# New places in the written-out order of the input projection of an mLSTM and attention encoder layer

## The chip, the cores and the metric

The kernel runs on one core of one Trainium2 chip. The metric is the device time of one execution in microseconds (us). The engines are TensorE (PE; its weight loads are PEld), VectorE (DVE), ScalarE (ACT), GpSimd (POOL) and SyncE (SP, which here only issues DMAs). They run side by side, each through its own list of instructions in a fixed order, and meet at semaphores.

## The reference

Each of two sequences (1024 and 512 tokens, 1536 rows in all, 1024 features) goes through one encoder layer:

```
h = rmsnorm(x) * norm_pre ;  p = h @ w_in          # 1024 x 9744 weights, float32
q_m,k_m,v_m,o_m,z_m,if_raw,q_a,k_a,v_a,z_a,g_m,g_a = split(p)
h_mem = mLSTM forward + mLSTM backward              # 4 heads of 256, chunks of 64
y_m = (h_mem * sigmoid(o_m) * silu(z_m)) @ w_mo
qa, ka = rope_2d(head_rms(q_a)), rope_2d(head_rms(k_a))   # 16 and 4 heads of 64
y_a = (softmax(qa ka^T / 8) v_a * silu(z_a)) @ w_ao
out = rmsnorm(x + (sigmoid(g_m)*y_m + sigmoid(g_a)*y_a) @ w_out) * norm_final
```

Everything is float32. Matrix products are made of three fast passes over values that are split into a high part and a low part (the rest that the high part lost): high by high, low by high, high by low.

## The kernel before

Four stages follow one another, with a barrier between: `project` (everything with `w_in`, and the rope of queries and keys), `attend`, `mlstm`, `finish`. The change touches `project` alone.

`project` makes h @ w_in in 38 **rounds** r: 2 passes p over 768 tokens each, with 19 groups of 512 columns each (9 with tokens on the partitions, 10 with features there). A round is a 2 by 2 block product done with 7 block products instead of 8 (Strassen's scheme in Winograd's form), named A11, A12, S2, S3, S1, A22, S4 = 0 to 6. Each of the 7 needs:

- on the token side, one of 7 blocks, transposed by TensorE ("flip", L1058), copied as high part by ScalarE ("act high", L947) and as low part by VectorE ("act low", L728). This is made once in a pass. Two PSUM banks take the flips in turn, so flip number f waits for the low part of flip f-2. A product of a pass's first round also waits for the low parts of its tokens;
- on the weight side, one of 7 blocks in float32. Four are sums of loaded ones: S3, S2, S1, A22, made by VectorE in this order ("rest", L753, L759, L761, L765; S1 and A22 in place). The high part is ScalarE's ("high", L960) and the low part GpSimd's (L623; VectorE's for S2 and A22, L769). Three buffers take the 7 blocks in turn;
- the result in one of two PSUM banks, read by "out" (ScalarE for A11, VectorE for the rest, L779 to L796). Product b+2 waits for out b: a late out holds TensorE.

For blocks that a sigmoid or SiLU goes over, ScalarE has "shape" (L971), and VectorE "gate product" (L803).

**The order is written out by hand.** `project_plan` (L172) gives each step a tick, with 7 ticks to a round and one to a product, so round r begins at tick 7r. Each engine's list is then sorted by tick. The ticks set nothing but the order on each engine; the waits set the times. A step waits for all that is ahead of it on its engine.

In the same list lie two guests. The **rope tiles** t = 0 to 11 (128 tokens each; 6 in each pass) have a base tick and a pace of about 1.1 (first six) or 1.25 ticks a unit: ScalarE's square and root, VectorE's and GpSimd's multiplies, GpSimd's "rope normalise" (L666), ScalarE's "rope high" (L1021 to L1023), VectorE's "rope low" in two parts (L913; L915, L916, L918), and then six groups of four transposes on TensorE ("rope transpose", L1109), each of which waits until the second part is complete (`doubled`), with their copies ("rope empty") and stores. The **second pass's tokens** are normalised during rounds 15, 16 and 17, and GpSimd makes the four token block sums of each ("sums", L632 to L640), which SP stores.

## Time and profile before

| | us |
|---|---|
| median of 3 executions | 2481.34 (2480.67 to 2481.47) |
| the profiled execution's own time | 2481.47 |
| its span, first to last instruction | 2479.4 |
| TensorE busy | 2293.3 (92%) |
| VectorE busy | 1598.3 (64%) |
| ScalarE busy | 1221.5 (49%) |
| GpSimd busy | 1143.1 (46%) |

`project` takes the first 1254.7 us of the span. Its first flip starts at 16.9 us, its first product at 26.0 us. An engine's busy share says how much it does; what holds TensorE is read from the waits ahead of single instructions. Where a row ends in brackets, these give the idle time of its engine just ahead of it and what released it.

### The profile page before, as it was taken

Reading aid. Unit: us, or ns where it says so; the run is one execution under the profiler, and the core shown is the slowest. Engines: PE = TensorE matmul, PEld = TensorE weight load, DVE = VectorE, ACT = ScalarE, POOL = GpSimd, SP = SyncE. Lnnn points to the kernel's source line nnn. Section 1 sums busy time; section 2 is a strip of 40 time slices with the busy share of each in tenths; the row PEclk is TensorE's granted clock in tenths of the full one; section 3 lists DMA queues with packets and bytes.
Section 4 is the critical chain, followed back from the end, with each engine's and each line's share of the span. In section 5 each row is a group of like instructions: output and inputs, shape, how many; then the busy total and the mean of one; then the engine's idle time right before and its main releaser. Section 6 shows DMA issues by size and latency. Waiting matters only on the chain. (4 is left out here: it accounts for less than half of the span.)

```text
span 2479.4 us, 38165 instructions
## 1 busy us (share of the span) xinstructions
PE 2293.3 (92%) x14261; PEld 2105.2 (85%) x14261; DVE 1598.3 (64%) x2159; ACT 1221.5 (49%) x1956; POOL 1143.1 (46%) x626
## 2 busy tenths in 40 slices
PE   5999999999999999999969998989689995999998
PEld 5999999999999999999957777777578884888887
DVE  5566786767657667776548887888588872113222
ACT  4234653455533564345437887878578762220121
POOL 1455555545345545655437777777400003443420
PEclk9999999999999999999989999999899997999999
DMA  3334444465634444444352322321245525663332
GB/s 129 120 117 150 132 156 150 140 215 180 223 120 137 138 133 148 151 155 159 115 178 86 94 92 82 94 71 33 61 149 165 160 78 186 221 208 99 126 120 85
DMA packets 203457, 331.88 MB, mean 134 GB/s; under 512 B 10288, under 2 KB 96144, under 8 KB 203280
## 3 DMA queue, kind: packets, MB, share of 16 engines
q1 hardware_dynamic: 177712, 275.57, 34.2%
q10 hardware_dynamic: 25568, 54.01, 5.8%
q8 instruction: 104, 1.70, 0.3%
q14 instruction: 73, 0.60, 0.1%
HBM read 223.18 MB, written 106.37 MB: 133 GB/s over the span
## 5 line engine op out<-in xcount | busy, mean ns | idle before, releaser
L623 POOL TENSOR_TENSOR a_w_lo<-a_raw,a_w_hi 128x1024 fp32r<-128x1024 f32 (+1 forms) x152 | 394.3, 2595 | 321.6 <-ACT a_w_hi L960 321.4
L1082 PE MATMUL a_acc<-a_w_hi,a_act_hi 128*128 128x256 f32 (+1 forms) x1512 | 435.1, 288 | 11.2 <-DVE a_stage L794 8.5
L1083 PE MATMUL a_acc<-a_w_lo,a_act_hi 128*128 128x256 f32 (+1 forms) x1512 | 430.6, 285 | 0.0
L1084 PE MATMUL a_acc<-a_w_hi,a_act_lo 128*128 128x256 f32 (+1 forms) x1512 | 430.5, 285 | 0.0
L1082 PE MATMUL a_acc<-a_act_hi,a_w_hi 128*128 128x384 f32 x1120 | 381.7, 341 | 16.4 <-DVE a_stage L794 12.1
L1084 PE MATMUL a_acc<-a_act_hi,a_w_lo 128*128 128x384 f32 x1120 | 376.0, 336 | 0.0
L1083 PE MATMUL a_acc<-a_act_lo,a_w_hi 128*128 128x384 f32 x1120 | 375.8, 336 | 0.0
L1783 POOL TENSOR_TENSOR t_prob<-t_prob,t_rsum 128x1024 f32<-128x1024 f32 (+1 forms) x192 | 308.2, 1609 | 126.0 <-DVE t_rsum L1803 126.0
L960 ACT ACTIVATE a_w_hi<-a_raw 128x1024 fp32r<-128x1024 f32 (+1 forms) x190 | 201.4, 1060 | 330.8 <-PE a_acc L1084 324.0
L1082 PEld LDWEIGHTS a_acc<-a_w_hi,a_act_hi 128*128 128x128 f32 x1512 | 292.3, 193 | 13.1 <-issue 9.6
L1083 PEld LDWEIGHTS a_acc<-a_w_lo,a_act_hi 128*128 128x128 f32 x1512 | 292.2, 193 | 0.0
L1084 PEld LDWEIGHTS a_acc<-a_w_hi,a_act_lo 128*128 128x128 f32 x1512 | 292.1, 193 | 0.0
L794 DVE TENSOR_TENSOR a_stage<-a_parts,a_acc 128x768 f32<-128x768 f32 (+2 forms) x152 | 144.2, 948 | 164.1 <-PE a_acc L1084 163.8
L1082 PEld LDWEIGHTS a_acc<-a_act_hi,a_w_hi 128*128 128x128 f32 x1120 | 211.4, 189 | 20.8 <-issue 15.9
L2086 POOL TENSOR_TENSOR f_w_lo<-f_raw,f_w_hi 128x512 fp32r<-128x512 f32 x48 | 63.7, 1357 | 354.1 <-ACT f_w_hi L2102 354.1
L1799 DVE TENSOR_REDUCE t_nmax<-t_scr 128x1 f32<-128x1024 f32 (+1 forms) x192 | 199.4, 1039 | 35.7 <-PE t_scr L1862 35.5
L1809 DVE TENSOR_TENSOR t_pt_lo<-t_flip,t_pt_hi 128x512 fp32r<-128x512 f32 x320 | 206.9, 680 | 18.3 <-issue 10.3
L1862 PE MATMUL t_scr<-t_k,t_q 128*128 128x512 f32 x640 | 185.8, 406 | 29.7 <-DMA t_k<-stacks 19.5
L1830 ACT ACTIVATE t_prob<-t_scr,t_nmax 128x1024 f32<-128x1024 f32 (+1 forms) x192 | 187.5, 977 | 49.1 <-DVE t_nmax L1799 33.5
L1083 PEld LDWEIGHTS a_acc<-a_act_lo,a_w_hi 128*128 128x128 f32 x1120 | 211.5, 189 | 0.0
L1084 PEld LDWEIGHTS a_acc<-a_act_hi,a_w_lo 128*128 128x128 f32 x1120 | 211.2, 189 | 0.0
L1871 PE MATMUL t_flip<-t_ident,t_prob 128*128 128x128 f32 x1280 | 183.6, 277 | 25.5 <-DVE t_pt_lo L1809 25.3
(217 smaller groups left out, 5045.5 us busy)
## 6 DMA issues: line engine op xcount, KB each, us to landing
a_raw<-w_in SPq DMA_DIRECT2D x56, 1024.0 KB, 5.3
p_feat<-a_stage ACTq DMA_DIRECT2D x40, 768.0 KB, 4.3
stacks<-a_guest SPq DMA_DIRECT2D x72, 256.0 KB, 2.7
a_raw<-w_in SPq DMA_DIRECT2D x32, 512.0 KB, 4.7
p_tok<-a_stage ACTq DMA_DIRECT2D x20, 768.0 KB, 3.6
t_q<-stacks SPq DMA_DIRECT2D x8, 1536.0 KB, 6.5
t_k<-stacks SPq DMA_DIRECT2D x16, 768.0 KB, 8.9
m_raw<-p_feat SPq DMA_DIRECT2D x24, 512.0 KB, 4.0
```

The costliest lines, as they stand in the source:

```text
L623: nc.gpsimd.tensor_sub(slot_of(w_lo, r, b), weights_of(r, b), slot_of(w_hi, r, b).bitcast(F32))\
L794: ins = nc.vector.tensor_add(out, known[:, :, skip:], a[:, :, skip:])
L960: nc.scalar.activation(slot_of(w_hi, r, b), weights_of(r, b), ACT.Copy).then_inc(hi_made, 1)
L1082: nc.tensor.matmul(out, s_hi, m_hi, start=begin, stop=False)
L1083: nc.tensor.matmul(out, s_hi, m_lo, start=False, stop=False)
L1084: last = nc.tensor.matmul(out, s_lo, m_hi, start=False, stop=end)
L1783: nc.gpsimd.tensor_mul(prob[n % 3][:, 0:w], prob[n % 3][:, 0:w], rsum[:, 1, n % 4:n % 4 + 1].to_broadcast([P, w])).then_inc(normed, 1)
L1799: nc.vector.tensor_reduce(out=nmax[:, n % 4:n % 4 + 1], in_=scr[n % 2][:, 0:w], axis=AX.X, op=ALU.max, negate=True).then_inc(max_made, 1)
L1809: nc.vector.tensor_sub(pt_lo[b][place(m, i)], flip[x % FLIPS][:], pt_hi[b][place(m, i)].bitcast(F32)).then_inc(lo_made[x % FLIPS], 1)
L1830: nc.scalar.activation(prob[n % 3][:, 0:w], scr[n % 2][:, 0:w], ACT.Exp, bias=nmax[:, n % 4:n % 4 + 1], accum_out=rsum[:, 0, n % 4:n % 4 + ...
L1862: ins = nc.tensor.matmul(scr[n % 2][:, i * CH:(i + 1) * CH], q_t[s][:, hd % 2, q * P:(q + 1) * P], k_t[s][:, part, keys], start=(part == 0 ...
L1871: ins = nc.tensor.transpose(flip[x % FLIPS][:, j, :], prob[n % 3][:, (4 * i + j) * P:(4 * i + j + 1) * P], ident[:])
```

## The change

The change gives steps of `project_plan` other ticks; what is computed stays the same.

- First round: the three flips of each of the blocks S2 to S4 stood at 0.45, 0.65 and 0.85 after the tick, between the thirds of a product (at 0, 0.33, 0.67); they stand at 0.7, 0.8 and 0.9, behind its last third.
- Weight sums of a round that starts at s: S3 from s-1 to s-1.7, S2 from s-0.02 to s-1.4, S1 from s+0.98 to s-0.2, A22 from s+1.98 to s+0.7.
- ScalarE's high part of S2 from s+0.4 to s+0.05, VectorE's low part of it from s+0.65 to s+0.4.
- Rope tiles: GpSimd's normalise 0.3 units earlier, rope high 0.4, rope low 0.9 and 1.0, the transposes, with what follows them, 1.5 units earlier.
- The four token sums of each of rounds 15 to 17 are one step, where they were four steps 0.6 apart. Their instructions and waits are the same.

```diff
--- before.py
+++ after.py
@@ -197,7 +197,7 @@
         for i, b in enumerate((S2, S3, S1, A22, S4)):
             if b not in (S1, A22):
                 at("dve", i + 0.05 + 0.1 * j, "first sums", b, j)
-            flip(0, b, j, 1.45 + i + 0.2 * j)
+            flip(0, b, j, 1.7 + i + 0.1 * j)
         base = PRE_AT + PRODUCTS * j
         if j == 0:
             at("sp", base - 0.5, "load gain")
@@ -205,9 +205,8 @@
             t = 2 * HTT + h * HTT + j
             at("sp", base + 0.1 * h, "load x", t)
             token_tile(t, base + 1.5 + 0.5 * h)
-        for i in range(4):
-            at("pool", base + 2.7 + 0.6 * i, "sums", j, i)
-        at("sp", base + 5.2, "store blocks", j)
+        at("pool", base + 2.8, "sums", 1, j)
+        at("sp", base + 5.0, "store blocks", j)
     for b in range(PRODUCTS):
         old = PRODUCTS * (NPROJ - 1) + b
         at("sp", old - 0.6, "load block", b)
@@ -220,15 +219,15 @@
         gated = funcs[0] is not funcs[1]
         at("sp", start - 6.5 if r else -8.5, "load weights", r, 0)
         at("sp", start - 4.0 if r else -8.4, "load weights", r, 1)
-        at("dve", start - 1.0, "rest", r, S3)
-        at("dve", start - 0.02, "rest", r, S2)
-        at("dve", start + 0.98, "rest", r, S1)
-        at("dve", start + 1.98, "rest", r, A22)
+        at("dve", start - 1.7, "rest", r, S3)
+        at("dve", start - 1.4, "rest", r, S2)
+        at("dve", start - 0.2, "rest", r, S1)
+        at("dve", start + 0.7, "rest", r, A22)
         n = HTT if tokens else 2
         for b in range(PRODUCTS):
             q = start + b
-            at("act", q - 2.5 if q < 2 else q - (1.6 if b == S2 else 1.95), "high", r, b)
-            at("pool" if b in POOL_LOWS else "dve", q - 1.6 + (0.25 if b == S2 else 0), "low", r, b)
+            at("act", q - 1.95 if q > 1 else q - 2.5, "high", r, b)
+            at("pool" if b in POOL_LOWS else "dve", q - 1.6, "low", r, b)
             for i in range(n):
                 at("pe", q + i / n, "product", r, b, i)
             at("act" if b == A11 else "dve", q + 1.05, "out", r, b)
@@ -256,18 +255,18 @@
         for engine, tick, kind in (
                 ("sp", 0.3, "load tile"), ("dve", 1.5, "tables"), ("act", 1.6, "rope square"), ("dve", 2.0, "sum squares"),
                 ("act", 2.4, "rope root"), ("dve", 2.9, "invert"), ("dve", 4.2, "add"),
-                ("act", 6.3, "rope high"), ("sp", 8.4, "store v")):
+                ("act", 5.9, "rope high"), ("sp", 7.0, "store v")):
             at(engine, base + pace * tick, kind, t)
         for i in range(2):
             at("dve", base + pace * (2.5 + 0.7 * i), "cosine", t, i)
             for h in range(2):
                 at("pool", base + pace * (2.2 + 0.8 * h + 0.4 * i), "sine", t, i, h)
-            at("pool", base + pace * (4.8 + 0.7 * i), "rope normalise", t, i)
-            at("dve", base + pace * (7.1 + 0.6 * i), "rope low", t, i)
+            at("pool", base + pace * (4.5 + 0.7 * i), "rope normalise", t, i)
+            at("dve", base + pace * (6.2 + 0.5 * i), "rope low", t, i)
         for f in range(RBANKS):
-            tick = base + pace * (8.7 + 0.75 * f)
+            tick = base + pace * (7.2 + 0.75 * f)
             at("pe", tick, "rope transpose", t, f)
-            at("act", tick + 0.25 * pace, "rope empty", t, f)
+            at("act", tick + 0.3 * pace, "rope empty", t, f)
             at("sp", tick + 0.6 * pace, "store stack", t, f)
     for steps in plan.values():
         steps.sort()
@@ -623,22 +622,17 @@
                         nc.gpsimd.tensor_sub(slot_of(w_lo, r, b), weights_of(r, b), slot_of(w_hi, r, b).bitcast(F32))\
                             .then_inc(lo_pool, 1)
                     elif kind == "sums":
-                        j, i = n
+                        p, j = n
                         upper, lower = xt[j], xt[HTT + j]
-                        if i == 0:
-                            pool.wait_ge(h_made, CREDIT + tile_no[3 * HTT + j] + 1)
-                            if j:
-                                pool.wait_ge(blocks_stored, CREDIT + 16 * 4 * j)
-                            ins = nc.gpsimd.tensor_add(sums[:, 2, :], lower[:, 0:CH], lower[:, CH:D])
-                        elif i == 1:
-                            pool.wait_ge(sums_made, CREDIT + 4 * j + 1)
-                            ins = nc.gpsimd.tensor_sub(sums[:, 0, :], sums[:, 2, :], upper[:, 0:CH])
-                        elif i == 2:
-                            ins = nc.gpsimd.tensor_sub(sums[:, 1, :], upper[:, 0:CH], lower[:, 0:CH])
-                        else:
-                            pool.wait_ge(sums_made, CREDIT + 4 * j + 3)
-                            ins = nc.gpsimd.tensor_sub(sums[:, 3, :], upper[:, CH:D], sums[:, 0, :])
-                        ins.then_inc(sums_made, 1)
+                        pool.wait_ge(h_made, CREDIT + tile_no[2 * HTT * p + HTT + j] + 1)
+                        if j:
+                            pool.wait_ge(blocks_stored, CREDIT + 16 * 4 * j)
+                        nc.gpsimd.tensor_add(sums[:, 2, :], lower[:, 0:CH], lower[:, CH:D]).then_inc(sums_made, 1)
+                        pool.wait_ge(sums_made, CREDIT + 4 * j + 1)
+                        nc.gpsimd.tensor_sub(sums[:, 0, :], sums[:, 2, :], upper[:, 0:CH]).then_inc(sums_made, 1)
+                        nc.gpsimd.tensor_sub(sums[:, 1, :], upper[:, 0:CH], lower[:, 0:CH]).then_inc(sums_made, 1)
+                        pool.wait_ge(sums_made, CREDIT + 4 * j + 3)
+                        nc.gpsimd.tensor_sub(sums[:, 3, :], upper[:, CH:D], sums[:, 0, :]).then_inc(sums_made, 1)
                     elif kind == "swap gains":
 
                         pool.wait_ge(rope_gain, CREDIT + 32)
```

What it does to the order. First **VectorE around rope tile 3** (end of round 9, start of round 10; `a_guest` holds the rope data, L753, L759, L761, L765 are the weight sums S3, S2, S1, A22, L794 an out). Before:

```order
L753 TENSOR_TENSOR a_rest<-a_raw 128x1024
L794 TENSOR_TENSOR a_stage<-a_parts,a_acc 128x2x384
L759 TENSOR_TENSOR a_rest<-a_rest,a_raw 128x1024
L794 TENSOR_TENSOR a_stage<-a_parts,a_acc 128x2x384
L769 TENSOR_TENSOR a_w_lo<-a_rest,a_w_hi 128x1024
L913 TENSOR_TENSOR a_guest<-a_guest 128x16x64
L761 TENSOR_TENSOR a_raw<-a_raw 128x4x256
L915 TENSOR_TENSOR a_guest<-a_guest 128x4x64
L916 TENSOR_TENSOR a_guest<-a_guest 128x4x64
L918 COPY a_guest<-a_guest 128x8x64
L765 TENSOR_TENSOR a_raw<-a_raw,a_rest 128x4x256
L794 TENSOR_TENSOR a_stage<-a_parts,a_acc 128x2x384
```

With the change (its lines are 6 lower: L747, L753, L755, L759 are the weight sums, L788 an out, L907 to L912 the rope low parts, L763 a low part of weights):

```order
L747 TENSOR_TENSOR a_rest<-a_raw 128x1024
L753 TENSOR_TENSOR a_rest<-a_rest,a_raw 128x1024
L788 TENSOR_TENSOR a_stage<-a_parts,a_acc 128x2x384
L907 TENSOR_TENSOR a_guest<-a_guest 128x16x64
L755 TENSOR_TENSOR a_raw<-a_raw 128x4x256
L788 TENSOR_TENSOR a_stage<-a_parts,a_acc 128x2x384
L909 TENSOR_TENSOR a_guest<-a_guest 128x4x64
L910 TENSOR_TENSOR a_guest<-a_guest 128x4x64
L912 COPY a_guest<-a_guest 128x8x64
L763 TENSOR_TENSOR a_w_lo<-a_rest,a_w_hi 128x1024
L759 TENSOR_TENSOR a_raw<-a_raw,a_rest 128x4x256
L788 TENSOR_TENSOR a_stage<-a_parts,a_acc 128x2x384
```

The sums S3 and S2 now follow each other ahead of an out, the first rope low part stands right behind that out, and a whole out (L788) stands between the two rope low parts. The low part of S2 (L763) has gone behind them.

Second **GpSimd in round 15** (L623 are low parts of weights, L632 to L640 the token sums). Before:

```order
L623 TENSOR_TENSOR a_w_lo<-a_rest,a_w_hi 128x1024
L632 TENSOR_TENSOR a_guest<-a_guest 128x512
L635 TENSOR_TENSOR a_guest<-a_guest 128x512
L623 TENSOR_TENSOR a_w_lo<-a_raw,a_w_hi 128x1024
L637 TENSOR_TENSOR a_guest<-a_guest 128x512
L640 TENSOR_TENSOR a_guest<-a_guest 128x512
L623 TENSOR_TENSOR a_w_lo<-a_raw,a_w_hi 128x1024 x3
```

With the change (L622, and L630 to L635):

```order
L622 TENSOR_TENSOR a_w_lo<-a_rest,a_w_hi 128x1024
L630 TENSOR_TENSOR a_guest<-a_guest 128x512
L632 TENSOR_TENSOR a_guest<-a_guest 128x512
L633 TENSOR_TENSOR a_guest<-a_guest 128x512
L635 TENSOR_TENSOR a_guest<-a_guest 128x512
L622 TENSOR_TENSOR a_w_lo<-a_raw,a_w_hi 128x1024 x4
L622 TENSOR_TENSOR a_w_lo<-a_rest,a_w_hi 128x1024
```

The low part of weight block S1 stood between the second and third sum, and now stands behind the fourth. On TensorE the first transposes of rope tile 3 stood behind the first half of round 10's third product, and now stand behind its first product.

## Rows read from the trace of the kernel before

**Rows 1.** The page: the TensorE clock granted in 40 slices, in tenths.
```profile
PEclk9999999999999999999989999999899997999999
```

**Rows 2.** Waits of TensorE, 0:1256 us: released by, total us, times, longest.
```profile
PE a_acc L1082 <- DVE a_stage L794: 20.6, 15, 3.4
PE a_flip L1058 <- DVE a_act_lo L728: 8.7, 4, 6.1
PE a_acc L1082 <- POOL a_w_lo L623: 6.7, 6, 1.7
```

**Rows 3.** Timeline, PE: two waits behind a stage sum; start, us, instruction, [idle].
```profile
183.09 0.35 PE L1082 MATMUL a_acc<-a_w_hi,a_act_hi 128*128 128x256 f32 x1 [0.78 <-DVE a_stage L794]
...
1147.73 0.41 PE L1082 MATMUL a_acc<-a_act_hi,a_w_hi 128*128 128x384 f32 x1 [1.24 <-DVE a_stage L794]
```

**Rows 4.** Timeline, DVE, round 16: the out of the second product.
```profile
573.59 0.94 DVE L794 TENSOR_TENSOR a_stage<-a_parts,a_acc 128x768 f32<-128x768 f32 x1
```

**Rows 5.** Timeline, PE, flips of block S3 in the first round.
```profile
51.47 1.03 PE L1058 MATMUL a_flip<-a_ident,a_guest 128*128 128x128 f32 x8
```

**Rows 6.** Timeline, DVE, the low parts of those flips.
```profile
52.73 1.29 DVE L728 TENSOR_TENSOR a_act_lo<-a_flip,a_act_hi 128x512 fp32r<-128x512 f32 x2 [1.68 <-ACT a_act_hi L947]
```

**Rows 7.** Timeline, ACT, end of the high parts for tiles 3, 9 and 10.
```profile
368.42 0.40 ACT L1023 ACTIVATE a_guest<-a_guest 128x256 fp32r<-128x256 f32 x1
...
1017.61 0.41 ACT L1023 ACTIVATE a_guest<-a_guest 128x256 fp32r<-128x256 f32 x1
...
1085.83 0.40 ACT L1023 ACTIVATE a_guest<-a_guest 128x256 fp32r<-128x256 f32 x1
```

**Rows 8.** Timeline, PE, where the change puts the transposes of tiles 3, 9, 10.
```profile
371.75 0.33 PE L1082 MATMUL a_acc<-a_act_hi,a_w_hi 128*128 128x384 f32 x1
371.92 0.33 PE L1083 MATMUL a_acc<-a_act_lo,a_w_hi 128*128 128x384 f32 x1
...
1024.90 0.33 PE L1082 MATMUL a_acc<-a_act_hi,a_w_hi 128*128 128x384 f32 x1
...
1090.46 0.33 PE L1082 MATMUL a_acc<-a_act_hi,a_w_hi 128*128 128x384 f32 x1
```

**Rows 9.** Groups of DVE by form: rope low parts; busy us, mean ns.
```profile
L913 DVE TENSOR_TENSOR a_guest<-a_guest 128x1024 f32<-128x1024 f32 x12 | 18.7, 1558 | 1.0 <-ACT a_guest L1023 1.0
L915 DVE TENSOR_TENSOR a_guest<-a_guest 128x256 f32<-128x256 f32 x12 | 16.7, 1394 | 0.0
L918 DVE COPY a_guest<-a_guest 128x512 f32<-128x512 f32 x12 | 7.2, 601 | 0.4
L916 DVE TENSOR_TENSOR a_guest<-a_guest 128x256 f32<-128x256 f32 x12 | 7.2, 597 | 0.0
```

**Rows 10.** Timeline, DVE, tile 3: weight sum and a rope part undisturbed.
```profile
372.34 1.21 DVE L761 TENSOR_TENSOR a_raw<-a_raw 128x1024 f32<-128x1024 f32 x1
373.48 0.42 DVE L915 TENSOR_TENSOR a_guest<-a_guest 128x256 f32<-128x256 f32 x1
```

**Rows 11.** Timeline, POOL, round 16: four sums and the low parts between.
```profile
572.61 2.18 POOL L632 TENSOR_TENSOR a_guest<-a_guest 128x512 f32<-128x512 f32 x1 [1.16 <-DVE a_guest L721]
574.87 1.29 POOL L635 TENSOR_TENSOR a_guest<-a_guest 128x512 f32<-128x512 f32 x1
576.12 2.37 POOL L623 TENSOR_TENSOR a_w_lo<-a_raw,a_w_hi 128x1024 fp32r<-128x1024 f32 x1
578.46 2.27 POOL L637 TENSOR_TENSOR a_guest<-a_guest 128x512 f32<-128x512 f32 x1
580.80 1.30 POOL L640 TENSOR_TENSOR a_guest<-a_guest 128x512 f32<-128x512 f32 x1
```

**Rows 12.** Timeline, PE, round 16: third and fourth product begin.
```profile
574.67 0.41 PE L1082 MATMUL a_acc<-a_act_hi,a_w_hi 128*128 128x384 f32 x1 [2.07 <-DVE a_stage L794]
...
580.51 0.33 PE L1082 MATMUL a_acc<-a_act_hi,a_w_hi 128*128 128x384 f32 x1
```

**Rows 13.** Stretch 572.6 to 579.1 us: busy of each engine, clock (PEclk), DMA.
```profile
572.60:579.10 6.50, 4.43 (x17) 4.46 (x18) 5.59 (x4) 1.79 (x2) 6.41 (x4) 0.74 0.01 3
```

## The prediction, made before the changed kernel ran

> **What bounds the kernel now.** I read the page first: TensorE is busy 92% of the span, the others 46 to 64%, and its clock is at nine tenths or more in all but three of the 40 slices [rows 1]. So whatever the change gives or takes must come out of time in which TensorE waits, or out of its clock. `project`, the only stage that changes, is a chain of 266 block products on TensorE; the other engines prepare operands and empty banks, and cost something only where TensorE comes to them too early. Next I read the list of TensorE's waits over `project` [rows 2]. Apart from the 16.9 us before the first flip, which the change leaves alone, TensorE waits 20.6 us in 15 pieces for an out on VectorE, 8.7 us for low parts of flips, and 6.7 us for GpSimd's low parts of weights: 36 us, some 1.5% of the time. That is all that a better order could win. Then the timeline around each wait shows what stood ahead of the late step on its engine, and the order before and after shows what stands there now.
>
> **The weight sums: a gain.** The timeline sorts the 20.6 us. Seven waits lie ahead of the fourth product of a round (S3), which needs the out of the second; ahead of that out VectorE makes the weight sum A22. The first and the last of them last 0.78 and 1.24 us [rows 3], and the seven together 7.7. Three more of 2.1 us lie at the same place in rounds 15 to 17 (below), and the rest, some 6.5 us, ahead of the second product, where a weight sum (S2) stands ahead of the last out of the round before. The change puts the sum A22 more than a tick earlier, off the path of the second out. A weight sum undisturbed lasts 1.21 us [rows 10], and most of the seven waits are no longer than that: I take 7 of the 7.7 us. In the other place the sum S1 takes the stand of the sum S2, with the same length and the same out behind it: 0. Between zero and 14 us are the bounds, if none or both of the places are cured. The two sums S3 and S2 now stand together behind the fifth out; two sums (2.4 us) and an out (0.94) [rows 4, 10] fit into the time of one product, 24 matmuls 0.17 us apart or 4.2 us [rows 8], so they hold nothing as long as no rope step is there too. The earlier high and low parts of S2 win nothing on TensorE, since its third product was not waiting for them: 0, covered by the product ahead.
>
> **The rope tiles: a loss.** The transposes move forward 1.5 units, the rope low parts that they wait for only 1.0 and 0.9, and the high part before those only 0.4. So the margin shrinks at both joints. Before, TensorE met finished data in all but one of the twelve tiles. What cannot move is the end of the high part, since it waits for GpSimd's normalise, whose place among GpSimd's steps is the same as before. For tile 3 the high part ends at 368.42 + 0.40 = 368.8 us [rows 7], and TensorE reaches the new place of the transposes at 371.75 [rows 8]: 2.9 us. In tile 9 there are 6.9 us (1018.0 to 1024.90) and in tile 10 4.2 us (1086.2 to 1090.46). In that time VectorE has to do the first low part, an out that now stands between (and in tile 3 a weight sum too), and the three instructions of the second. Undisturbed that is 1.2 for the first part (as long as the equally large 1.21 us sum), 0.94 for the out, 0.42 twice, some 0.4 for the copy and 0.1 for the hand-over: 3.4 us. With the mean lengths of the twelve tiles it is 1.56 + 0.94 + 1.39 + 0.60 + 0.60 + 0.1 = 5.2 us [rows 4, 9]. So tile 3 waits 1.7 to 3.5 us (with 1.21 for its sum), tile 9 nothing, and tile 10 nothing to 1.0. The mean of the three is 0.6 to 1.5 us, and for twelve tiles 7 to 18 us. I take 16, since the means come from the very instructions at stake, and the other end asks that none of them is disturbed.
>
> What disturbs them shows in the group of L915: 1.39 us on average against 0.42 undisturbed [rows 9, 10]. By the Trainium skill, "SBUF — State Buffer", section "SBUF: two separate sides", a VectorE instruction with two inputs in SBUF and a GpSimd instruction that reads SBUF lock each other out for their whole length. The trace agrees: VectorE's sums beside a running GpSimd low part last until after its end. By that rule each low part of weights (2.37 us [rows 11]) that falls into such a gap comes on top, as the third rival below has it.
>
> **The first round: a loss.** The third flip of a block waits for the low part of the first, because two banks are all there are. Before, a third of a product (1.5 us) lay between the second flip and the third. Now nothing does. The pair of flips of S3 starts at 51.47 and takes 1.03 us; TensorE could begin a third at 52.3, as a flip of four takes it 0.43 us [rows 5]. The low part of the first starts at 52.73 and is done at about 53.4 (the pair takes 1.29, one about 0.7) [rows 6], and 0.1 us later the third flip starts: 1.2 us of waiting in each of the blocks S3, S1, A22 and S4, where 0.9 us were lost in one before. In S4 the two weight sums of round 1 now stand ahead of that low part as well, of which I count another 1.2 us. Block S2 waits some 6 us before and after for VectorE's first token sums [rows 2], and begins at most 0.5 later. Sum: 4.8 - 0.9 + 1.2 + 0.4 = 5.5 us, with 3 and 8 as bounds.
>
> **The token sums: a loss.** In round 16 GpSimd's sums start at 572.61, when the last token tile is normalised. Before, the low part of weight block S1 slipped in behind the second sum and ended at 578.5 [rows 11], and the fifth product, which needs it, started at 580.51: margin 2 us [rows 12]. Now it stands behind all four: 572.6 + 2.18 + 1.29 + 2.27 + 1.30 + 0.2 = 579.9 us, or 578.1 if each takes 1.3, and 2.37 for the low part itself: 580.4 to 582.2. TensorE arrives earlier than before, though: the wait of 2.07 us ahead of the fourth product shrinks by the weight sum of 1.21 that has left that place, so it starts at about 573.5 and, at the full clock, the fifth wants to start 4.2 us later, at 577.7. The wait is 2.7 to 4.5 us, and I take 3.4. Against the 1.2 saved that is +2.2, three times: +6.6, rounded to 7 with the hand-overs. The clock fell to 0.74 on average in the 6.5 us around the wait of 2.07 us, which cost 1.7 us [rows 13]: after 2.07 us of idling TensorE had 1.2 in place of 2.4 GHz for a few microseconds. That can recur here as before, so it cancels; but waits of 3 us on a rope tile are new, and for one or two of them I add 2 us in all.
>
> **What I count at nothing.** SP's stores and loads of weights change places in a few rounds. The loads are issued a tick or more ahead of use and the stores move forward with what they wait for; if one of the second halves came late, the weight sum S3 would hold VectorE, but that sum keeps its place behind the fifth out. Range for it: 0 to +3.
>
> **The sum.** -7 + 16 + 5.5 + 7 + 2 = +23.5 us on the profiled execution's 2481.47 us, which stands 0.1 above the median: 2505 us. With the lower ends (-9, +7, +3, +3, 0) it is +4, with the upper ones (-5, +18, +8, +11, +5, and +3 for SP) +40.
>
> **Rivals.**
> - *The margins hold, and the outs win (faster).* VectorE gets every weight sum done before it matters. Then the seven waits (7.7) and the 6.5 us ahead of second products both go, the three waits of rounds 15 to 17 lose 1.2 each (3.6), and one or two slow stretches of the clock go too (1.7 each, 3 in all): -21. The first round still costs 3, the rope tiles nothing. That gives 2463. It needs the second rope low part to end before TensorE's new slot in all tiles; tile 10 speaks for it, tile 3, with 2.9 us for at least 4.6 us of work, against. Chance 0.15.
> - *Gain and loss cancel (same).* All losses at their lower ends and 9 us won: 2485, and with a few of the second-product waits gone 2480. For it: TensorE's wait in one place gives VectorE time to catch up in the next, so that waits are not additive. Chance 0.13.
> - *GpSimd's lock stretches the rope tiles and the token sums (slower than forecast).* If a low part of 2.37 us falls into most of the gaps, ten tiles wait 1.2 us longer (half of it) than I count, and an out behind the rope low part then comes late for its product too: +12 more, and another 3 for the clock: 2520. For it: L915 at three times its undisturbed length. Chance 0.2.
> - My forecast, 2492 to 2516, gets 0.52.
>
> The range of 2472 to 2523 leaves out the most of the faster case and the tail beyond the lock. Within 0.2% (5 us, about what a measurement of this kernel can tell from no change) I put 0.1; faster 0.18, slower 0.72.
>
> **What would show each step.** In the profile after: waits of TensorE's transposes (the line of L1109) for VectorE's rope copy, 12 to 20 us in all where there was 1; waits of the flips for low parts up from 8.7 to about 14 us; waits for GpSimd's low parts up by some 10 us, in three pieces of about 3.4 near 577, 610 and 543 us; waits for outs down from 20.6 to about 10. `project` should end near 1278 us, and the three stages after it keep their lengths. I am wrong if the transposes wait under 5 us in all, or if the waits for outs stay at 20.

## The result: slower by 1.5%, and the profile after

The changed kernel takes 2518.12 us (median of four, 2516.72 to 2524.28), the kernel before 2481.01 beside it: ratio 1.0154, 95% interval 1.0137 to 1.0172, some 38 us. The prediction said 2505, within 2472 to 2523, slower. The profiled execution took 2516.72 us (before 2481.47), its span is 35.3 us longer, and `project` ends at 1290.7 us for 1254.7 (+36.0), where 1278 was forecast. The three later stages keep their lengths within 2 us. All line numbers of the changed kernel below are 6 lower than before's (1 lower at L622); L788 is the out, L1076 a product's first pass, L1052 a flip, L1103 a rope transpose.

The page after gives TensorE 2301.1 us busy (92%), VectorE 1594.4 (63%), ScalarE 1224.8 (49%) and GpSimd 1122.7 (45%). Its clock row answers to [rows 1]:

```profile
PEclk8999999999999999999989999999989997999999
```

The waits of TensorE over `project` after, as [rows 2]: what waits and for what, total us, times, longest.

```profile
PE a_acc L1076 <- DVE a_stage L788: 26.2, 18, 3.6
PE a_flip L1052 <- DVE a_act_lo L722: 11.8, 7, 5.0
PE a_acc L1076 <- POOL a_w_lo L622: 11.5, 5, 3.1
PE a_flip L1103 <- DVE a_guest L912: 11.3, 7, 3.4
PE a_flip L1052 <- DVE a_guest L730: 4.7, 2, 4.5
```

Every group of waits grew. The waits for outs, from which the prediction took 10 us, went from 20.6 to 26.2. Flips went from 8.7 to 11.8 (and 2.5 to 4.7 for token sums), GpSimd's low parts from 6.7 to 11.5, transposes from 1.0 to 11.3. Together that is 26 of the 36 us; all idle time of TensorE in `project` grew by 27.7. The rest is TensorE being busy longer, 8.3 us, mostly at the lower clock.

Comparing the start of each product in the two traces places the loss: 8.3 us in the first round, nothing in rounds 1 to 3, 12.3 in rounds 4 to 14, 4.0 in 15 to 17, 11.4 in 18 to 35, nothing after. The rounds with loss in the middle and at the end are those with rope tiles and gate steps. Differences of a microsecond are within what two traces show without a cause: the kernels below that leave the first round alone start round 1 between 0.3 us earlier and 1.2 us later than before.

**A new wait at the first product of a round.** The seven waits ahead of fourth products [rows 3] are gone, as forecast. In their place stand waits of first products for outs: before, one of 0.23 us; after, nine with 13.4 us in all, up to 3.51. Round 22 on TensorE, and VectorE just before (start, us, instruction, [idle]):

```profile
783.04 0.36 PE L1076 MATMUL a_acc<-a_w_hi,a_act_hi 128*128 128x256 f32 x1 [1.80 <-DVE a_stage L788]
...
774.38 2.94 DVE L747 TENSOR_TENSOR a_rest<-a_raw 128x1024 f32<-128x1024 f32 x1
777.36 1.23 DVE L753 TENSOR_TENSOR a_rest<-a_rest,a_raw 128x1024 f32<-128x1024 f32 x1
778.50 2.43 DVE L852 TENSOR_SCALAR a_guest<-a_guest,a_peak 128x128 f32<-128x128 f32 x1
...
781.95 0.94 DVE L788 TENSOR_TENSOR a_stage<-a_parts,a_acc 128x768 f32<-128x768 f32 x1
```

The pair S3, S2 (L747, L753) took 4.2 us where the prediction put 2.4, and a gate step (L852 to L856) follows. So the last out but one of round 21 starts at 781.95, and TensorE waits 1.80 us for it.

Those 4.2 us are nothing special, and the trace before had them already. The groups of the two sums over 36 rounds, before (L753, L759) and after (L747, L753):

```profile
L753 DVE TENSOR_TENSOR a_rest<-a_raw 128x1024 f32<-128x1024 f32 x36 | 79.2, 2201 | 0.0
L759 DVE TENSOR_TENSOR a_rest<-a_rest,a_raw 128x1024 f32<-128x1024 f32 x36 | 74.0, 2056 | 0.0
```

```profile
L747 DVE TENSOR_TENSOR a_rest<-a_raw 128x1024 f32<-128x1024 f32 x36 | 91.9, 2554 | 0.6 <-issue 0.6
L753 DVE TENSOR_TENSOR a_rest<-a_rest,a_raw 128x1024 f32<-128x1024 f32 x36 | 53.4, 1484 | 1.1
```

On average the pair took 4.3 us before and 4.0 after, about as long as the 4.2 us of the product that was to cover it, and the out comes on top. In six of the nine rounds (4, 21, 22, 24, 32, 34; 11.1 of the 13.4 us) a rope or gate step stands in the gap as well. In the other three (10, 14, 28; 2.3 us) none does, and the pair took 3.4 to 5.4 us.

**The rope tiles.** The longest waits of the transposes are 3.39 us (tile 4) and 3.05 (tile 8). Tile 8 on TensorE, VectorE and GpSimd:

```profile
989.35 0.66 PE L1103 MATMUL a_flip<-a_ident,a_guest 128*128 128x128 f32 x4 [3.05 <-DVE a_guest L912]
...
983.87 0.41 DVE L909 TENSOR_TENSOR a_guest<-a_guest 128x256 f32<-128x256 f32 x1
984.20 2.61 DVE L910 TENSOR_TENSOR a_guest<-a_guest 128x256 f32<-128x256 f32 x1
986.85 2.44 DVE L912 COPY a_guest<-a_guest 128x512 f32<-128x512 f32 x1
...
984.01 2.53 POOL L622 TENSOR_TENSOR a_w_lo<-a_rest,a_w_hi 128x1024 fp32r<-128x1024 f32 x1 [6.29 <-ACT a_w_hi L954]
986.49 2.52 POOL L622 TENSOR_TENSOR a_w_lo<-a_raw,a_w_hi 128x1024 fp32r<-128x1024 f32 x1
```

Undisturbed, the instructions of the second rope part need some 0.4 us each [rows 10]. Here L910 ends 0.3 us after the first of GpSimd's low parts, and the copy 0.3 us after the second. What the transposes wait for is thus two low parts of weights. Over the twelve tiles, grouped by form (busy us, mean ns; [rows 9] before):

```profile
L907 DVE TENSOR_TENSOR a_guest<-a_guest 128x1024 f32<-128x1024 f32 x12 | 23.6, 1963 | 16.8 <-ACT a_guest L1017 16.8
L909 DVE TENSOR_TENSOR a_guest<-a_guest 128x256 f32<-128x256 f32 x12 | 9.5, 790 | 0.0
L910 DVE TENSOR_TENSOR a_guest<-a_guest 128x256 f32<-128x256 f32 x12 | 9.3, 779 | 0.0
L912 DVE COPY a_guest<-a_guest 128x512 f32<-128x512 f32 x12 | 7.1, 595 | 0.4
```

The four instructions take 49.5 us together where they took 49.8 before. They have not become longer; the transposes stand nearer behind them.

**The first round.** VectorE, then TensorE, at block S2 (L715 normalises tokens, L755 is the weight sum S1, L728 and L730 are the first token sums):

```profile
35.39 1.25 DVE L755 TENSOR_TENSOR a_raw<-a_raw 128x1056 f32<-128x1056 f32 x1
...
36.75 1.29 DVE L715 SCALAR_TENSOR_TENSOR a_guest<-a_guest,a_stat 128x1024 f32<-128x1024 f32 x1
38.07 2.78 DVE L728 TENSOR_TENSOR a_guest<-a_guest 128x512 f32<-128x512 f32 x1
40.88 0.69 DVE L730 TENSOR_TENSOR a_guest<-a_guest 128x512 f32<-128x512 f32 x1
...
41.63 1.12 PE L1052 MATMUL a_flip<-a_ident,a_guest 128*128 128x128 f32 x4 [4.48 <-DVE a_guest L730]
...
49.12 1.09 PE L1052 MATMUL a_flip<-a_ident,a_guest 128*128 128x128 f32 x4 [5.04 <-DVE a_act_lo L722]
```

The first token sum comes late and lasts 2.78 us where the later ones of its kind last 0.69. TensorE stops twice, and its clock is at its lower level from 41.0 to 54.7 us, that is from the end of the first stop on; before, it was so from 43.2 to 50.0. In the stretches of each (PE, PEld, DVE, ACT, POOL busy, then the granted clock), before and after:

```profile
43.20:50.00 6.80, 3.51 (x16) 3.54 (x17) 5.49 (x8) 1.57 (x2) 0.74 (x1) 0.50 0.00 1
```

```profile
41.00:54.70 13.70, 7.81 (x34) 7.04 (x35) 10.14 (x15) 2.76 (x4) 2.44 (x1) 0.50 0.00 1
```

**The token sums.** GpSimd in round 16 after, as [rows 11], and the fifth product:

```profile
594.10 1.27 POOL L630 TENSOR_TENSOR a_guest<-a_guest 128x512 f32<-128x512 f32 x1 [1.16 <-DVE a_guest L715]
...
598.07 2.14 POOL L635 TENSOR_TENSOR a_guest<-a_guest 128x512 f32<-128x512 f32 x1
600.17 4.68 POOL L622 TENSOR_TENSOR a_w_lo<-a_raw,a_w_hi 128x1024 fp32r<-128x1024 f32 x2
...
602.56 0.44 PE L1076 MATMUL a_acc<-a_act_hi,a_w_hi 128*128 128x384 f32 x1 [3.10 <-POOL a_w_lo L622]
```

Here the step went as written: the low part starts 6.1 us after the start of the sums, and the fifth product waits 3.13, 3.10 and 3.14 us in the three rounds (3.4 forecast).

### The profile page after: what moved, and what is told of

Same layout as the page of the kernel before. It is cut to its first block and busy times, and to the rows that moved or that the text cites. A ratio compares the mean times of both kernels' runs of the same rounds, so it can differ in the third digit from the quotient of the medians.

```text
span 2514.7 us, 38165 instructions
## 1 busy us (share of the span) xinstructions
PE 2301.1 (92%) x14261; PEld 2108.7 (84%) x14261; DVE 1594.4 (63%) x2159; ACT 1224.8 (49%) x1956; POOL 1122.7 (45%) x626
## 5 line engine op out<-in xcount | busy, mean ns | idle before, releaser
L622 POOL TENSOR_TENSOR a_w_lo<-a_raw,a_w_hi 128x1024 fp32r<-128x1024 f32 (+1 forms) x152 | 385.8, 2539 | 355.2 <-ACT a_w_hi L954 355.0
L1076 PE MATMUL a_acc<-a_w_hi,a_act_hi 128*128 128x256 f32 (+1 forms) x1512 | 435.8, 288 | 17.0 <-DVE a_stage L788 14.6
L1076 PE MATMUL a_acc<-a_act_hi,a_w_hi 128*128 128x384 f32 x1120 | 382.7, 342 | 22.4 <-DVE a_stage L788 11.6
L1076 PEld LDWEIGHTS a_acc<-a_w_hi,a_act_hi 128*128 128x128 f32 x1512 | 292.9, 194 | 19.3 <-issue 16.6
L788 DVE TENSOR_TENSOR a_stage<-a_parts,a_acc 128x768 f32<-128x768 f32 (+2 forms) x152 | 144.1, 948 | 202.7 <-PE a_acc L1078 202.5
L1076 PEld LDWEIGHTS a_acc<-a_act_hi,a_w_hi 128*128 128x128 f32 x1120 | 212.0, 189 | 27.9 <-issue 17.2
```

The lines of the kernel that those rows point to most:

```text
L622: nc.gpsimd.tensor_sub(slot_of(w_lo, r, b), weights_of(r, b), slot_of(w_hi, r, b).bitcast(F32))\
L788: ins = nc.vector.tensor_add(out, known[:, :, skip:], a[:, :, skip:])
L1076: nc.tensor.matmul(out, s_hi, m_hi, start=begin, stop=False)
```

## The experiments

Every ratio is to the kernel before, run beside it on the same chip. "Delay" is how much later the products of `project` start than before's, from the two traces.

### Each part alone

Four kernels: the kernel before with one part of the change each.

```diff
# flips alone
-            flip(0, b, j, 1.45 + i + 0.2 * j)
+            flip(0, b, j, 1.7 + i + 0.1 * j)
# weights alone: the four "rest" steps at -1.7, -1.4, -0.2, +0.7, and "high", "low" of S2
# rope alone: every hunk on the rope tiles
# sums alone (the store behind them at base + 5.0 as well)
-            at("pool", base + 2.7 + 0.6 * i, "sums", j, i)
+            at("pool", base + 2.8, "sums", j, i)
```

> The kernel before with the first part of the change alone: the flips of the first round stand behind the last third of each product. Theory A (the parts add up): this is the whole of the first round's loss, +6 to +8 us, since the two flips of a block take their banks and the third waits 1.07 us for the low part in four blocks, and the clock falls for longer. Theory B (the parts work on each other): only the four bank waits belong to it, 4 x 1.07 less the 0.9 us that one block lost before, +3 to +4 us; the rest of the first round's 8.5 us comes from the weight sums that stand ahead of the token normalisation on VectorE.

Measured: 2485.2 us, 1.0023 (1.0014 to 1.0032), 5.7 us, between the two theories. Delay 4.7 us after the first round, 4.6 up to round 26 and 3.1 from round 27 on, where a slow stretch of the clock did not recur; the waits of flips for low parts rise from 8.7 to 13.5.

> The kernel before with the weight steps alone at their new ticks (the four sums, the high and low part of S2). Theory A: +10 us: about 13 us of new waits ahead of first products, where two sums stand ahead of an out, 3 more ahead of second products, less the 7.7 ahead of fourth products and 3 x 1.1 in rounds 15 to 17, and 4 in the first round. Theory B: +2 to +5 us, since without the earlier rope low parts VectorE has room, and only the rounds with a rope step or a gate step between lose.

Measured: 2491.28 us, 1.0047 (1.0033 to 1.0061). The waits for outs rise to 26.5 us, GpSimd's fall to 2.1. First products wait 0.3 to 3.5 us for outs in nine rounds, mostly with the lengths of the whole change (r4 2.55, r22 1.80, r32 3.52); of the seven fourth-product waits 0.3 us is left. Delay 3.3 us after the first round: the first token sums come late (flip wait 6.8). So the part that was to win 7 us loses 12, near theory A's 10, and it alone makes the new waits.

> The kernel before with the rope steps alone at their new ticks. Theory A: +12 to +16 us: the transposes wait for the rope low parts some 11 us in all, as in the changed kernel, and outs behind rope low parts come late. Theory B: +5 to +9 us, since with the weight sums where they were, VectorE reaches the rope low parts earlier in some tiles, and the waits for outs do not grow.

Measured: 2503.54 us, 1.0099 (1.0084 to 1.0115), more than either theory has. The transposes wait 17.9 us in eight pieces. Yet the loss is 24.6 us (0.99% of 2480), more than those waits: something else in the part costs too.

> The kernel before with the four token sums of rounds 15 to 17 in one piece on GpSimd. Both theories: three waits of TensorE for GpSimd's low part of block S1 ahead of the fifth product. In the changed kernel they are 3.1 us each, but there the fourth product starts 1.1 us earlier than here, so here they should be about 2 us each: +6 us, or +8 if the clock falls behind them. Under +2 would say that the low part is not what the fifth product meets.

Measured: 2488.58 us, 1.0034 (1.0021 to 1.0048), the 8 us that were expected if the clock falls. GpSimd's waits rise from 6.7 to 12.2. The fifth product waits 1.3, 1.3 and 2.9 us, and a slow stretch stands in each of the three rounds, where there were two, the last of them 6.8 us long.

The four alone lose 0.23 + 0.47 + 0.99 + 0.34 = 2.03%, some 50 us; together they lose 1.54%. In the first round 4.7 and 3.3 add up to 8.0 of the 8.3 seen; elsewhere the parts cover each other. With the weight sums early, for instance, the transposes of tile 2 wait 1.47 us, where the rope part alone has 5.6.

### The pair of sums, and the sums behind the outs

```diff
# the changed kernel without the pair
-        at("dve", start - 1.4, "rest", r, S2)
+        at("dve", start - 0.94, "rest", r, S2)
```

> The changed kernel with the weight sum S2 behind the out of A22 (of the round before), where it stood directly behind the sum S3 and ahead of that out. Theory C: the waits ahead of first products, some 11 us in all (3.5 in round 32, 2.5 in round 4, 1.2 to 1.8 in five others), go nearly all, but two sums now stand ahead of the out of S4, and the waits ahead of second products grow from some 10 us by 4 to 8 us: 3 to 8 us faster than the changed kernel. Theory D: within 2 us of the changed kernel, as the waits only move one product on.

Measured: 2514.24 us, 1.0143 (1.0123 to 1.0163); its interval overlaps that of the changed kernel. The waits for outs fall from 26.2 to 15.9 us, and so the pair is what made them. But transposes (11.3 to 13.9), GpSimd's low parts (11.5 to 14.3), flips (11.8 to 12.3) and ScalarE's copies of results (0.7 to 2.8) take half of it back, and no more than 4 us show in the time. Theory C asked for 3 to 8 us, D for less than 2; the intervals leave both open for the time, and the waits decide for C.

```diff
# the kernel before, three sums moved just behind the out that stood behind them
-        at("dve", start - 1.0, "rest", r, S3)
-        at("dve", start - 0.02, "rest", r, S2)
+        at("dve", start - 0.94, "rest", r, S3)
+        at("dve", start + 0.06, "rest", r, S2)
...
-        at("dve", start + 1.98, "rest", r, A22)
+        at("dve", start + 2.1, "rest", r, A22)
```

> The kernel before with three weight sums just behind the outs that they stood just ahead of (S3 behind the out of A22, S2 behind the out of S4, A22 behind the out of A12), nothing else. Theory C (a wait for an out is what VectorE does between the out before and this one, so what matters is what stands directly ahead of an out): the seven waits ahead of fourth products (7.7 us), those ahead of second products (6.4 us) and 3 x 1.1 us in rounds 15 to 17 shrink to a few us, and a slow stretch or two of the clock goes: 10 to 18 us faster, 2461 to 2469 us. Theory D (VectorE has too much to do in those stretches, wherever a sum stands): the same waits come at the neighbouring product, and the time is within 3 us of before.

Measured: 2472.59 us, 0.9964 (0.9951 to 0.9978): faster than the kernel before. The waits of TensorE over `project` in this kernel:

```profile
PE a_flip L1058 <- DVE a_act_lo L728: 10.6, 6, 6.2
PE a_acc L1082 <- POOL a_w_lo L623: 9.4, 10, 1.6
PE a_acc L1082 <- DVE a_stage L794: 5.4, 7, 1.2
PE a_flip L1109 <- DVE a_guest L918: 3.7, 3, 2.3
...
PE a_acc L1082 <- DVE a_parts L779: 1.6, 1, 1.6
PE a_acc L1082 <- DVE a_parts L782: 1.4, 1, 1.4
```

The 20.6 us for outs [rows 2] are down to 5.4, or 8.4 with two waits for outs of the other kind (L779, L782), of which there was none before. Outside the first round the trace has no slow stretch of the clock, where there were four. Theory C asked for 10 to 18 us and gets 9. A gain was to be had where the prediction saw it, by a sum moved 0.06 to 0.12 ticks back past one out, not by up to 1.4 ticks forward. GpSimd's waits grow by 2.7, since sums behind outs feed it later, the flips' by 1.9, and the transposes' by 2.7.

```diff
# the same, and the token sums behind GpSimd's low part of S1
-            at("pool", base + 2.7 + 0.6 * i, "sums", j, i)
+            at("pool", base + 3.45 + 0.1 * i, "sums", j, i)
```

> The outs-first order with, in addition, the four token sums of rounds 15 to 17 behind GpSimd's low part of weight block S1, where two stood ahead of it. Theory C: with the wait ahead of the fourth product gone, the fifth would meet that low part 1 to 2 us too early in each of the three rounds; with the sums behind it, it does not: 3 to 6 us faster than the outs-first order alone. Otherwise, if the low part is held by something else than the sums, the same as that.

Measured: 2471.89 us, 0.9960 (0.9946 to 0.9974). GpSimd's waits fall from 9.4 to 7.1 us; the time can't be told from that of the kernel above.

```diff
# the same, and the rope transposes 0.3 units later
-            tick = base + pace * (8.7 + 0.75 * f)
+            tick = base + pace * (9.0 + 0.75 * f)
```

> The kernel before with its weight sums just behind the outs and the token sums behind GpSimd's low part of S1 (2472 us), and the rope transposes 0.3 units later. If the 3.7 us of waits of transposes in the kernel with the sums behind the outs are only a matter of their place, they go and the time is 2468 to 2470 us. If the delay only moves to the next wait on VectorE (for an out), or the later copies of the transposes by ScalarE hold its high parts, it stays at 2472 us or above.

Measured: 2469.03 us beside 2479.16, 0.9959 (0.9945 to 0.9973). Of the waits of transposes 0.3 us is left, those for outs rise from 5.2 to 7.4. The time fell into the expected 2468 to 2470, but the kernel before ran 2 us faster beside it too, and by its ratio it is equal to the two above: a gain is not shown. All three beat the kernel before by 0.4%, and so the changed one by 1.9%.

### What in the rope part loses

```diff
# rope steps of ScalarE, GpSimd and VectorE's low parts early; transposes, copies, stores as before
-                ("act", 6.3, "rope high"), ("sp", 8.4, "store v")):
+                ("act", 5.9, "rope high"), ("sp", 8.4, "store v")):
-            at("pool", base + pace * (4.8 + 0.7 * i), "rope normalise", t, i)
-            at("dve", base + pace * (7.1 + 0.6 * i), "rope low", t, i)
+            at("pool", base + pace * (4.5 + 0.7 * i), "rope normalise", t, i)
+            at("dve", base + pace * (6.2 + 0.5 * i), "rope low", t, i)
```

> The kernel before with the rope steps of ScalarE, GpSimd and VectorE at their new, earlier ticks, but the transposes with their copies and stores (and the store of v) where they were. Theory C: the loss of the rope part (+24 us alone) is the joint between the second rope low part and the transposes; with it undone nothing waits there, and VectorE's earlier low parts cost at most a few us of outs: within -3 to +4 us of the kernel before. Theory E (the loss is VectorE blocked behind ScalarE's high part, and outs behind the low parts): +8 to +15 us.

Measured: 2495.78 us, 1.0059 (1.0045 to 1.0072). Not one transpose waits, and still 14.6 us of the rope part's 24.6 are there, mostly as waits for outs (20.6 to 30.0, and 2.0 for an out of L796). I first read that as the low parts' own doing, since they now stand ahead of outs. The next kernel leaves just them at their old place.

```diff
# ScalarE's high part, GpSimd's normalise and the store of v early; VectorE's low parts and transposes as before
-                ("act", 6.3, "rope high"), ("sp", 8.4, "store v")):
+                ("act", 5.9, "rope high"), ("sp", 7.0, "store v")):
-            at("pool", base + pace * (4.8 + 0.7 * i), "rope normalise", t, i)
+            at("pool", base + pace * (4.5 + 0.7 * i), "rope normalise", t, i)
```

> The kernel before, with GpSimd's rope normalise and ScalarE's rope high at their new places, and VectorE's rope low parts and the transposes where they were. Theory E (the rope part loses because VectorE's rope low parts now stand ahead of outs and weight sums): without the moved low parts the time stays at that of before, 2481 +/- 3 us, with waits for outs at 18 to 23 us. Theory F (ScalarE's high part, or GpSimd's normalise, moved in front of high and low parts of weights, is what delays the operands and outs): most of the 14 to 17 us of the kernel with late transposes stays, 2492 us or more, with waits for GpSimd's or ScalarE's parts of weights or for outs up by over 8 us.

Measured: 2491.09 us, 1.0050 (1.0033 to 1.0067): Theory E falls, for 12 us are there without the low parts moved. In the traces TensorE, VectorE and GpSimd go through exactly their old lists: the steps of GpSimd kept their places among the others. On ScalarE two rope high parts changed places with a high part of weights, and SP's stores of v moved; that is all. The waits for outs rise from 20.6 to 27.2, and the traces show just two places: 6.3 us in round 8 (rope tile 2) and 5.2 in round 28 (tile 8), the rounds of the two exchanges. Round 8 before, on ScalarE, VectorE and GpSimd (L960 makes high parts of weights, L1021 to L1023 rope high; on VectorE L769 is the low part of S2, L913 the first rope low part, L765 the sum A22):

```profile
307.78 1.04 ACT L960 ACTIVATE a_w_hi<-a_rest 128x1024 fp32r<-128x1024 f32 x1
308.73 1.04 ACT L1021 ACTIVATE a_guest<-a_guest 128x1024 fp32r<-128x1024 f32 x1
...
311.14 1.22 DVE L913 TENSOR_TENSOR a_guest<-a_guest 128x1024 f32<-128x1024 f32 x1
312.27 3.44 DVE L765 TENSOR_TENSOR a_raw<-a_raw,a_rest 128x1024 f32<-128x1024 f32 x1
315.63 0.94 DVE L794 TENSOR_TENSOR a_stage<-a_parts,a_acc 128x768 f32<-128x768 f32 x1
...
312.11 2.52 POOL L623 TENSOR_TENSOR a_w_lo<-a_rest,a_w_hi 128x1024 fp32r<-128x1024 f32 x1 [7.06 <-ACT a_w_hi L960]
```

And in the experiment, with the product that waits:

```profile
307.38 1.04 ACT L1021 ACTIVATE a_guest<-a_guest 128x1024 fp32r<-128x1024 f32 x1
...
308.95 1.04 ACT L960 ACTIVATE a_w_hi<-a_rest 128x1024 fp32r<-128x1024 f32 x1
...
310.02 1.23 DVE L769 TENSOR_TENSOR a_w_lo<-a_rest,a_w_hi 128x1024 fp32r<-128x1024 f32 x1 [1.55 <-ACT a_w_hi L960]
...
312.30 3.44 DVE L913 TENSOR_TENSOR a_guest<-a_guest 128x1024 f32<-128x1024 f32 x1
315.66 3.36 DVE L765 TENSOR_TENSOR a_raw<-a_raw,a_rest 128x1024 f32<-128x1024 f32 x1
318.94 0.94 DVE L794 TENSOR_TENSOR a_stage<-a_parts,a_acc 128x768 f32<-128x768 f32 x1
...
311.71 2.94 POOL L623 TENSOR_TENSOR a_w_lo<-a_rest,a_w_hi 128x1024 fp32r<-128x1024 f32 x1 [7.06 <-ACT a_w_hi L960]
314.61 3.32 POOL L623 TENSOR_TENSOR a_w_lo<-a_raw,a_w_hi 128x1024 fp32r<-128x1024 f32 x1
...
320.03 0.55 PE L1082 MATMUL a_acc<-a_w_hi,a_act_hi 128*128 128x256 f32 x1 [4.15 <-DVE a_stage L794]
```

This is the clearest reading of the case. ScalarE's rope high now stands ahead of a weight high part, which comes 1.2 us later. VectorE's low part waits for it, 1.55 us, and L913 starts at 312.30 where it started at 311.14 (this trace runs 0.4 us ahead up to there, so against GpSimd it is the full 1.55 us later). Before, it ran just ahead of GpSimd's low part and took 1.22 us; now it starts 0.6 us after GpSimd and ends with it, plus 1.1 us: 3.44. The next sum meets the next low part of GpSimd, so the out is 3.3 us late. TensorE waits 4.15 us where it waited 0.72, and its granted clock is 0.50 from 319.1 to 325.9 (0.41 us a matmul for 0.28), which brings 3.4 us of waiting to 6.3 of delay. Round 28 repeats it with the same lengths: L913 takes 3.43 us for 1.22, and TensorE waits 4.28 us for 1.01. By the Trainium skill, "SBUF — State Buffer", section "SBUF: two separate sides", the port pair that both engines share is an exclusive lock, and whichever starts first has it for the whole instruction; the rows agree: of the same two instructions the one that starts 1 us ahead of GpSimd takes 1.22 us, and the one that starts 0.6 us behind it 3.44.

The moved low parts add 14.6 - 12 = 2 to 3 us to that (less than the intervals), and the earlier transposes 24.6 - 14.6 = 10.

```diff
# the changed kernel with all rope steps at their old ticks
-                ("act", 5.9, "rope high"), ("sp", 7.0, "store v")):
+                ("act", 6.3, "rope high"), ("sp", 8.4, "store v")):
...
-            tick = base + pace * (7.2 + 0.75 * f)
+            tick = base + pace * (8.7 + 0.75 * f)
```

> The changed kernel with every rope step back at its old place; flips, weight steps and token sums as changed. Alone, the four parts cost 5.7, 11.7, 24.6 and 8.4 us, 50 together, where the whole change costs 38. If the rope part is worth the same in company as alone (24.6 us), this kernel takes 2494 us. If the parts cover each other, the three that are left add up among themselves (26 us) and the rope part is worth only some 12 us on top of them: 2505 to 2508 us, with waits for outs near 26 us, since those of the weight steps stay, and none for the transposes.

Measured: 2507.49 us (four times between 2503.81 and 2513.13), 1.0124 (1.0106 to 1.0141). In company the rope part is worth 1.0154 - 1.0124 = 0.30%, some 7 us, against 24.6 alone: the parts cover each other. The two profiled executions differ by 12.9 us, so it may be anything from 7 to 13. The products of `project` end 21.2 us late for 36.0. The waits for outs stay at 24.5, and the transposes still wait 2.4 us, where none was expected.

### The first round

```diff
# the changed kernel, the four weight sums of round 0 alone at their old ticks (first of four shown)
-        at("dve", start - 1.7, "rest", r, S3)
+        at("dve", start - (1.7 if r else 1.0), "rest", r, S3)
```

> The changed kernel with the four weight sums of round 0 alone at their old ticks. Theory: the first round loses 3.5 to 4 us because the sums S3 and S2 of round 0 stand ahead of the normalisation of the first tokens of the second half on VectorE, so that the first token sums and the first flip of S2 come late. Then the wait ahead of that flip shrinks, the delay after the first round falls from 8.5 to about 5 us (what the flips alone gave), and the time is 2514 to 2515 us. Rival: the late part is the waiting of the flips for their low parts behind the sums of round 1, which this kernel keeps: 2518 us, and 8.5 us after the first round.

Measured: 2522.37 us (2514.57 to 2523.81), 1.0167 (1.0148 to 1.0186). The delay after the first round falls from 8.3 to 4.8 us (the expectation had read 8.5), and the first token sums no longer hold a flip (4.7 to 0.8), so the place is the right one. But the time isn't better. The trace gives back 3.7 us in round 8, 3.0 in rounds 15 and 16, and 1.4 in round 32. The edit is confined to round 0; later rounds have the same order and only begin 3.4 us sooner.

Round 8 shows how. In both traces TensorE waits the same ahead of the round's second product, 1.96 us in the changed kernel and 1.95 here. There the clock is at its lower level behind that wait (320.9 to 324.3), the slower product holds ScalarE's next high part of weights, and GpSimd's second low part starts at 327.60, 0.25 us behind VectorE's copy, which takes 0.43 us. Here the granted clock stays at 1.00 (316.9 to 323.3), and GpSimd is first:

```profile
323.86 2.45 DVE L912 COPY a_guest<-a_guest 128x512 f32<-128x512 f32 x1
...
323.51 2.51 POOL L622 TENSOR_TENSOR a_w_lo<-a_raw,a_w_hi 128x1024 fp32r<-128x1024 f32 x1
```

The transposes of tile 2 wait 4.94 us for that copy instead of 1.47. Rounds 15, 16 and 32 differ by the clock too: here slow stretches of 3.4 us begin at 569.1 and 603.2 us, behind waits as long as those of the changed kernel, where that one has none, and the one in round 32 lasts 6.8 us for 3.4. Why the clock fell behind one wait and not behind its equal is open. So the time of one execution depends on where the clock fell in it. Of the four of this kernel one took 2514.57 us, what was expected, with a mean granted clock of 0.973; the other three took 2522.2 to 2523.8 with 0.970. The changed kernel's four spread over 8 us in the same way. What the 3.4 us of the first round are worth in the time is not shown.

## Why the prediction was right, and where it was wrong

The direction was right, the time lay within the range, and the losses in the first round, at the rope tiles and at the token sums were there. The likeliest number, 2505, was 13 us short. That the time lay in the range is in part luck: the four parts measured alone (5.7, 11.7, 24.6 and 8.4 us) add up to 2531, above the upper end of 2523, and only their covering each other, which the sum did not have, brought it back. By its own test ("if the waits for outs stay at 20") it was wrong about the outs, which went to 26.2; two steps failed there, a third left out a cost, and others were mis-sized.

- **Weight sums, forecast -7, the step that failed.** The waits ahead of fourth products did go. What failed is the sentence that the pair S3 and S2 "hold nothing as long as no rope step is there too". It took the sum at 1.21 us [rows 10], a single undisturbed row of another sum (S1); the groups of S3 and S2 themselves had means of 2.20 and 2.06 us in the trace before. And it named its own exception, a rope step in the gap, without a price: 11.1 us came in six rounds where a rope or gate step was there, 2.3 us in three where none was. First products then wait 13.4 us for outs in place of 0.23. That the undisturbed length would be the rule was the same mistake that the rope part of the prediction avoided with its means.
- **S1 in the stand of S2, forecast 0.** The waits ahead of second products rose from 7.0 to 9.9 us. Small, but not nothing: S1 then stands behind whatever the pair has delayed, as I read it; it was not tested by itself. With the weight part alone the whole step costs 11.7 us, 3.3 of it in the first round. Even without these the forecast was off by some 15.
- **Rope tiles, forecast +16.** In waits of transposes it was 17.9 us alone and 11.3 in the change; the range of 12 to 20 was just missed. The three tiles that it was worked out from wait 1.10 us (tile 3, for 1.7 to 3.5) and nothing; tiles 4 and 8, which were not looked at, wait 3.39 and 3.05, so the size was in part luck. The mechanism (margins shrink at both joints) holds for 10 us. What it left out is that ScalarE's high part, moved ahead of a weight high part, makes VectorE late: 12 us alone, none of it at a transpose, in two places. The text counted each moved step by who waits for *it*, not by what it was moved ahead of.
- **First round, forecast +5.5, measured +8.3.** The flips alone gave 4.7, with third flips that wait 1.07 us where 1.2 was put, so that term was close. The missing 3.4 us are weight sums of round 0 ahead of the token normalisation; the prediction had looked only at those of round 1, and let block S2 begin "at most 0.5 later", where its first flip starts at 41.63 us for 36.88. The lower clock lasted 13.7 us for 6.8; half of TensorE's busy 7.81 us there against half of 3.51 is 2.2 us of the 8.3.
- **Token sums, forecast +7, measured +4.0.** The wait was 3.1 us each (3.4 forecast), and the fourth product's wait shrank from 2.07 to 0.97, as said. The clock is what differs: the two slow stretches behind those waits before (that of [rows 13], and one like it in round 15), 1.7 us each, did not recur in this execution (behind the same three waits in the kernel of the first-round experiment two did), and the prediction had let them cancel. Alone, this part cost 8.4. In all, the waits for GpSimd grew by 4.8 us and not by the 10 of the forecast: 5.1 us of older ones, in rounds 4, 9 and 11, went away. They are gone with the weight part alone too (6.7 to 2.1), a gain of the earlier weight steps that was counted at nothing.
- **The clock, +2.** The forecast had it for one or two rope tiles, and two there are (behind the waits of tiles 4 and 8). But outside the first round there are five slow stretches with 20.4 us for four with 13.6, and the longer one in the first round comes on top: some 5.5 us net. The other three stand behind a wait of a first product (round 32) and of second ones (rounds 6 and 8; the one of round 6 was there before).
- **The sum.** Terms were added as if independent. The parts alone add up to 50 us and together cost 38. Waits of one engine cover each other, which the rival on cancelling waits had, though with too large an effect. The lock rival (2520) lies nearest to the time, but not by its own path: it had the rope tiles wait 12 us longer than the 16 of the forecast, and they waited 11.3. Where disturbed lengths did cost what the forecast had not counted was ahead of outs.

## What to carry to other kernels

In a written-out order, price a moved step by what it is moved ahead of on its own engine, and by what that then holds on the next, before asking who waits for the step itself. In this kernel work that is not urgent was better just behind the out that frees a bank than ahead of it: a shift of a tenth of a tick past one out won 0.4%, and shifts of 0.7 to 1.4 ticks forward lost 0.5%. Two engines that lock each other out have lengths that depend on which starts first, so take the mean of the very group that moves, and not one undisturbed row of its like, and measure parts together as well as alone.

## What the runs showed of the hardware

- A VectorE sum of two SBUF inputs (128x1024) took 1.22 us when it began 1 us ahead of a GpSimd sum, and 3.44 us when it began 0.6 us behind.
- A VectorE copy of 128x512 went from 0.43 to 2.44 us beside GpSimd, so one-input copies are held too: the same copy took 0.43 us when it began 0.25 us ahead of GpSimd's low part, and 2.45 when it began 0.35 us behind.
- With two stops of 4.5 and 5.0 us TensorE was granted 0.50 of its clock (1.2 GHz) for 13.7 us, from the end of the first on; after three stops of 3.1 us in rounds 15 to 17 no slow stretch followed in the changed kernel and two followed in the kernel of the first-round experiment, where two of the three waits of 2.07 us before had been followed by slow ones of 3.4 us. Of two equal stops of 1.96 and 1.95 us, at the same product of two kernels, one was followed by 3.4 us at 0.50 and the other by 6.4 us at 1.00. Why is open.
